# Sums of squares of the DeltaNet output: one wide pass of ScalarE and one reduction of VectorE in place of four passes with accumulation

### What is the reference?

```
_, o = lax.scan(step, s0, xs)
o = jnp.moveaxis(o, 0, 2).reshape(bsz, N_HEADS_DN, seq, HEAD_DIM).transpose(0, 2, 1, 3)
o = o * lax.rsqrt(jnp.mean(o * o, axis=-1, keepdims=True) + RMS_EPS) * norm_w.astype(f32)
o = o * jax.nn.silu(z.astype(f32).reshape(bsz, seq, N_HEADS_DN, HEAD_DIM))
```

### What was edited?

One activation squares all 512 columns of `SO` into `oz` (float32), without accumulation. VectorE sums `oz` by head with one `tensor_reduce`, waits for that result, adds `q2`, and then writes the product with the gate into `oz`. ScalarE's wait for the previous use of `oz` by GpSimd (`l_y`) and VectorE's wait for the earlier scale (`n_rs`) change places accordingly; `sqj` goes.

```diff
                 if r == 7 and owned(t):
                     o = local(t)
                     if o:
-                        act.wait_ge(n_rs, o)
-                    act.wait_ge(s_o, 2 * (o + 1))
-                    for h in range(NH):
-                        act.activation(out=sqj[:, hs(h)], in_=SO[:, hs(h)], func=AF.Square, accum_out=oss[o % 2][:, h:h + 1]).then_inc(n_sq, 1)
+                        act.wait_ge(l_y, o)
+                    act.activation(out=oz[:], in_=SO[:], func=AF.Square)._wait_ge(s_o, 2 * (o + 1)).then_inc(n_sq, 1)
...
                 if r == 8 and owned(t):
                     o = local(t)
-                    dve.tensor_tensor(out=oss[o % 2][:, 4:8], in0=oss[o % 2][:, 0:4], in1=q2[:, o, :], op=ALU.add)._wait_ge(n_sq, 4 * (o + 1)).then_inc(v_rs, 1)
-                    if o:
-                        dve.wait_ge(l_y, o)
+                    if o > 1:
+                        dve.wait_ge(n_rs, o - 1)
+                    dve.tensor_reduce(out=oss[o % 2][:, 0:4], in_=heads(oz[:]), axis=AX.X, op=ALU.add)._wait_ge(n_sq, o + 1).then_inc(v_ss, 1)
+                    dve.wait_ge(v_ss, o + 1)
+                    dve.tensor_tensor(out=oss[o % 2][:, 4:8], in0=oss[o % 2][:, 0:4], in1=q2[:, o, :], op=ALU.add).then_inc(v_rs, 1)
                     dve.tensor_tensor(out=oz[:], in0=SO[:], in1=zs[(t // 4) % 2][:, t % 2, :], op=ALU.mult).then_inc(v_oz, 1)
```

More of the change, by code:

```diff
@@ L626, in stage_mix @@
     S32, Sg, Sbf = w512('S32', F32), w512('Sg', F32), w512('Sbf', BF16)
-    oz, sqj, yk = w512('oz', F32), w512('sqj', BF16), f2('yk', [128, 512], BF16)
+    oz, yk = w512('oz', F32), f2('yk', [128, 512], BF16)
     oss = f2('oss', [128, 12], F32)
@@ L650, in stage_mix @@
     n_vn, n_sq, n_ln, n_rs, n_y = (sem(n) for n in ('n_vn', 'n_sq', 'n_ln', 'n_rs', 'n_y'))
-    v_bf, v_32, v_rs, v_oz = (sem(n) for n in ('v_bf', 'v_32', 'v_rs', 'v_oz'))
+    v_bf, v_32, v_rs, v_oz, v_ss = (sem(n) for n in ('v_bf', 'v_32', 'v_rs', 'v_oz', 'v_ss'))
     l_sg, l_y = sem('l_sg'), sem('l_y')
```

### What does the profiler show before the change?

How to read it: one execution, slowest core, us unless ns; L and a number is a source line. 1 busy time by engine, 2 the same in 40 slices (tenths; PEclk the granted TensorE clock), 3 DMA queues, 4 the chain that set the end, 5 groups by cost and what they waited for, 6 DMA issues and landing times. The chain is left out here.

```text
span 1571.4 us, 30670 instructions; the slowest of 8 cores (1547.7 to 1571.4 us)
## 1 busy us (share of the span) xinstructions
PE 1202.6 (77%) x10636; PEld 826.1 (53%) x10636; DVE 916.4 (58%) x1510; ACT 778.6 (50%) x1502; POOL 805.0 (51%) x768
## 2 busy tenths in 40 slices
PE   2877888988854787888888888859950888888881
PEld 1334444443433666676767677736740656656560
DVE  1854867776755666777777777737840143443432
ACT  1533445444433666777777777733310344444431
POOL 4744555555652444454555555527744044655645
PEclk9999999999985999999999999989955789999996
DMA  9913233221114655555577544332219848778740
GB/s 145 175 34 73 69 68 75 48 59 39 35 42 99 108 97 121 116 138 114 105 133 141 123 89 91 67 105 81 94 41 320 321 154 321 274 281 300 269 191 25
DMA packets 70339, 203.53 MB, mean 130 GB/s; under 512 B 8224, under 2 KB 34080, under 8 KB 63792
## 3 DMA queue, kind: packets, MB, share of 16 engines
q0 software_dynamic: 20192, 129.33, 33.0%
q1 hardware_dynamic: 50000, 72.23, 15.8%
HBM read 215.25 MB, written 69.43 MB: 181 GB/s over the span
## 5 line engine op out<-in xcount | busy, mean ns | idle before, releaser
L392 DVE SCALAR_TENSOR_TENSOR acc<-raw,cw,acc 128x512 f32<-128x512 f32 (+1 forms) x288 | 258.1, 899 | 134.3 <-ACT acc L344 103.5
L950 ACT ACTIVATE PT<-bank 128x512 bf16<-128x512 f32 x288 | 171.7, 596 | 61.5 <-PE bank L828 49.7
L268 PE MATMUL bank<-xT,wsl 128*128 128x512 bf16 (+1 forms) x768 | 170.5, 371 | 29.2 <-DMA wsl<-w_sl 20.0
L1356 PE MATMUL bank<-exT,W 128*128 128x256 bf16 x1408 | 173.4, 280 | 0.0
L1356 PEld LDWEIGHTS bank<-exT,W 128*128 128x128 bf16 x1408 | 140.5, 101 | 33.5 <-issue 6.8
L1568 DVE TENSOR_TENSOR t<-bank,sg 128x512 f32<-128x512 f32 x44 | 30.0, 681 | 216.9 <-PE bank L1356 216.9
L1009 DVE CAST Bk<-bank 128x512 bf16<-128x512 f32 x128 | 88.1, 688 | 78.8 <-PE bank L730 78.7
L823 PE MATMUL bank<-qT,kT 128*128 128x256 bf16 x576 | 111.3, 275 | 26.9 <-ACT PT L950 25.4
L268 PEld LDWEIGHTS bank<-xT,wsl 128*128 128x128 bf16 x768 | 76.3, 103 | 102.9 <-issue 51.8
L1368 PE MATMUL bank<-W,he 128*128 128x512 bf16 x352 | 96.2, 422 | 41.5 <-DVE he L1572 41.5
L840 PE MATMUL bank<-V,PT 128*128 128x129 bf16 x1152 | 114.1, 222 | 14.1 <-issue 6.4
(11 more groups left out here) (269 smaller groups left out, 2859.5 us busy)
## 6 DMA issues: line engine op xcount, KB each, us to landing
s_we<-w_e POOLq DMA_DIRECT2D x16, 1536.0 KB, 13.0
s_hx<-c_pad SPq DMA_DIRECT2D x11, 1032.0 KB, 8.9
hin<-s_hx SPq DMA_DIRECT2D x11, 1032.0 KB, 16.7
xT<-xT POOLq DMA_DIRECT2D x8, 1024.0 KB, 12.1
GR<-s_gr SPq DMA_DIRECT2D x32, 256.0 KB, 9.4
xt<-x_own SPq DMA_DIRECT2D x16, 512.0 KB, 3.5
wsl<-w_sl POOLq DMA_DIRECT2D x20, 256.0 KB, 38.1
s_kn<-qc SPq DMA_DIRECT2D x32, 128.0 KB, 2.7
```

The source lines that it names most:

```text
L268: ins = pe.matmul(bk[:, 0:n], lhsT=wsl[slice_of(u)][:, c, :], rhs=x[:, c, t0:t0 + n], start=(c == 0), stop=(c == 7))
L392: ins = dve.scalar_tensor_tensor(out=acc[m][:, 0:w], in0=raw[m][:, k:k + w], scalar=cw[:, comp_of(u), k:k + 1], in1=acc[m][:, 0:w], op0=AL ...
L950: act.activation(out=PT[u % 3][:], in_=S[:], func=AF.Exp, scale=SCALE)._wait_ge(t_sc, u + 1).then_inc(t_ex, 1)
L1356: ins = pe.matmul(bk[:, jc * 256:(jc + 1) * 256], lhsT=W[k % NW][:, w0:w0 + 128], rhs=xT[k // NX % 2][:, c, :], start=(c == 0), stop=(c == 7))
```

### How long did it take before?

| | before |
|---|---|
| median of 3 runs | 1572.26 us |
| lowest, highest | 1569.4, 1613.2 us |
| the profiled execution's own time | 1572.95 us |
| its span on the slowest core | 1571.4 us |
| busy, share of the span: TensorE matmul | 1202.6 us, 77% |
| VectorE | 916.4 us, 58% |
| ScalarE | 778.6 us, 50% |
| GpSimd | 805.0 us, 51% |
| four squares a tile (L934) | 64 passes of 290 ns, each with a read of its sum of 223 ns (medians) |

### What was expected?

No engine is full in the mixing stage; the queue last at a round's end counts, here VectorE's. 16 x 0.8 = 13 us at most, less about a quarter, gives +9 us: 1581 us, range 1567 to 1591.

### Did it help?

The edit cost 0.59% of the run time.

| | before | after |
|---|---|---|
| median of 7 runs each | 1569.72 us | 1580.09 us |
| ratio of the two | | 1.0059, 95% interval 1.0035 to 1.0084 |
| span of the profiled execution, slowest core | 1571.4 us | 1578.6 us |
| ScalarE idle before the Ln (times) | 12.6 us (15) | 32.3 us (16) |

The account below looks back on a forecast made before the run.

Parts of the forecast that it names:

- ScalarE's gain: Squares in rounds 7 and 8 of an owned tile: ScalarE gets back some 0.5 us, ending at the Ln's wait for VectorE.
- the idle time alone: Before the Ln: ScalarE already sits idle for VectorE's add in 15 of the 16 owned tiles, 12.6 us in all.
- The slip of 0.8 us a tile: VectorE's queue ahead of the add: 0.60 to 0.68 us pass plus 0.17 us wait move Ln and Exp back about 0.8 us.
- three things that slip with the Ln: Round 8 exponential with the next scores, copy of B0, GpSimd's scaling of oz: all move back with the Ln, about 0.8 us.
- The other outcome that the prediction allowed for: Round 8 exponential does not hold the ring, rounds 0 and 1 absorb the slip, ScalarE's 0.5 us counts per tile: about 1564 us.
- the ring: The ring of scores, which the exponential of attention in round 8 was taken to hold; no size of its own given.
- the quarter taken up by later waits: After the slip: later waits take up about a quarter of 13 us at most, leaving +9 us, 0.6%.
- The sum: Over the owned tiles: 16 x 0.8 = 13 us at most, before later waits.

### Why was the prediction right?

**The main cause.** The change made the kernel 0.6% slower (ratio 1.0059, 1.0035 to 1.0084), because a reduction of 0.67 us was put into VectorE's list ahead of the small add for which ScalarE was already waiting: ScalarE's idle time before the Ln of the scale grew from 12.6 to 32.3 us in the 16 owned tiles, those whose output the core normalises. The measure of it is the stretch from ScalarE's copy of WT in round 7 to its copy of B0 in round 0 of the next tile, which spans rounds 7 and 8. With only a reduction of that size added to the kernel before, the four squares kept, the kernel ran at 1.0049 (1.0028 to 1.0070), and this stretch took 4.66 us in owned tiles in place of 3.86; in the changed kernel it takes 4.65. With the same reduction one place further down, behind the product with the gate, the kernel ran at 1.0010 (0.9983 to 1.0038), and the stretch took 3.87 us.

**ScalarE's gain was forecast as real and worthless.** The prediction said that the four passes hold ScalarE for 1.00 us and not for the sum of their durations, that one pass would hold it for about 0.5 us, and that this gain would end at the wait for VectorE. The wide pass holds it for 0.47 us. With the wide square alone and no reduction the kernel ran at 0.9989 (0.9963 to 1.0015), and the exponential of round 8 started 3.34 us behind the copy of WT, exactly as before: 7.3 us saved in the squares came back as idle time before the Ln, 19.9 us in place of 12.6. The Trainium skill, Perfetto Trace Analysis, section "Optimizing Scalar/DVE Operations", says that grouping into larger operations can improve throughput if the engine is saturated. That condition is not met here: ScalarE was busy for 50% of the span and was waiting at this place, and the grouping bought nothing.

**What bounds the rounds.** VectorE's passes ahead of the add are three scalings and the decay pass, 0.6 us apart. The decay pass starts 2.21 us behind the copy of WT in an owned tile of the kernel before, 2.20 us behind it with the wide square alone, and 2.21 us in a tile that is not owned and has no squares at all. So the squares did not hold VectorE up, and shorter ones could not bring the add forward. This could have been read from the trace before. It is a stronger argument against a gain than the idle time alone, and the prediction did not use it. The scale that follows the squares is not hidden: the copy of B0 comes 3.82 us behind WT in that owned tile, behind the add, the Ln, the Exp and the exponential of attention, and 3.45 us in the other one, where it waits for TensorE's transposes of the decayed tile.

**The slip of 0.8 us a tile was right.** The prediction added the reduction (0.60 to 0.68 us) and a wait for its result (0.17 us). Measured were 0.67 us and 0.10 us, the add starting 0.77 us behind the reduction, and the Ln, the Exp, the exponential of round 8, the copy of B0 and GpSimd's scaling of `oz` all moved by 0.79 us. The Trainium skill, VectorE: DVE Perf Modes, section "The perf-mode tier table", lists `tensor_reduce` in the slowest mode only for every type and memory. The trace is in keeping with it: 676 ns over 512 columns of float32 beside 684 ns for the product over as many, though the reduction writes 4 columns and the product 512.

**By which way the slip travels.** The prediction named three things that slip with the Ln: the exponential of round 8 with the next scores, the copy of B0, and GpSimd's scaling of `oz`. All three slip, but only the copy of B0, with what stands behind it on ScalarE, is shown to hold the rounds that follow. With the exponential put ahead of the Ln in the changed kernel, it started 1.78 us sooner and the next scores 1.14 us sooner, while the Ln stayed as late. The copy of B0 gained 0.48 us, which is the time for which the exponential holds ScalarE. Rounds 0 to 7 became no shorter by the early scores (395.1 us beside 394.8) and no longer by GpSimd's scaling, which started as late as in the changed kernel. So the delay goes from the add by Ln and Exp along ScalarE's list to the copy of B0. The other outcome that the prediction allowed for rested on the round 8 exponential not holding the ring, and that much is borne out; its other two parts, that the slip is absorbed and that ScalarE's 0.5 us counts, are not.

**The step that isn't borne out is the quarter taken up by later waits.** The sum was 13 us at most, cut to 9 us for waits that would absorb the rest. Taking for each tile the least of the 8 cores, the 32 stretches from the copy of B0 to the copy of WT (rounds 0 to 7) took 394.5 us before and 394.8 us after: undisturbed rounds absorb nothing. Between the first and the last mark, where 14 of the 16 owned tiles lie, the loss is 10.6 us; from the last copy of WT to the end of the stage, where the other two lie, it is 0.8 us. With the 0.3 us in rounds 0 to 7 that makes some 11.7 us or 0.75%. The measured 0.59% has an interval that holds both numbers. Single cores of the kernel before differ by more than the effect (506.0 to 523.6 us from the first copy of B0 to the last), and the mean of rounds 0 to 7 over the cores, with the disturbed tiles in it, fell from 404.7 to 401.7 us. Whether that 3 us is absorption or chance stays open. That the forecast of 1581 us lies within 1 us of the measured median of 1580.09 us is in part luck: it was counted from 1572.26 us, the median of three runs before, where the median of seven is 1569.72 us.

### What carries over to other kernels?

When an engine waits for another one, work moved from the waiting engine to the late one cost its full length here, and the work saved turned into idle time: look at who ended the wait before you shift work. Where every engine runs its list in order, the place in the list can count more than the amount: the same 0.67 us pass cost 0.79 us a tile ahead of the awaited add, and little if anything (the time cannot tell it from zero) right behind the product that follows it. To see whether an operation is hidden, compare when the late engine's pass starts in tiles with and without that operation (here 2.21 us behind WT in both kinds). The means of a whole stretch can agree by accident: here they were 3.86 and 3.85 us, while single tiles took 3.82 us with the squares and 3.45 or about 4.1 us without them.

### What did the runs show of the hardware?

Four narrow squares with a read of their sum each (290 and 223 ns in the records, 2.05 us as a sum) held ScalarE for 1.00 us, while one pass over the same 512 columns held it for 0.47 us, though its record says 0.61 us: the distance between starts is the price, not the record. A VectorE pass that needs the result of the reduction started 0.10 us after the end of its record, while successors without such a need start 0.08 us before the end of the record in front of them (991.81 + 0.68 against 992.41), so the handover cost 0.18 us. In the kernel before, the stretch from WT to B0 repeats to 0.01 us on all 8 cores in every owned tile. The cores still differ by up to 18 us within this stage, and on the longest of them (core 6) three stretches from B0 to WT hold 13.0 us (6.4, 3.9 and 2.7 us) of the 21.3 us by which all 32 exceed the least of the cores.
